# The second layer's conditioning product, moved from the attention input to the grouped attention

## The edit

The 24 conditioning blocks leave `attn_in`'s list and become a range "condition" of the weight stream, between `attn_in` and `attn_out`. A class with the hooks that `attention` already has for work beside it runs them during the grouped attention: of every four steps the first has no product, the second two, the third and fourth one each. The high and low splits, the loads, the copies of the rows and the transposes move with them. With work beside it, `attention` allocates one output accumulator in place of two.

```diff
-class ConditionBetween:
-    after = [4, 5, 6, 7, 9, 9, 10, 10, 12, 12, 13, 13, 15, 15, 16, 16, 18, 18, 19, 19, 21, 21, 22, 22]
...
+class ConditionBeside:
+    per, groups = 4, 6
...
+    def use(self, w, name):
+        self.w, self.name = w, name
+        self.first, self.end = w.ranges[name]
+        self.limit = w.split_limit(name)
+
+    def blocks_at(self, i):
+        g, s = divmod(i, self.per)
+        return [] if g >= self.groups else [[], [0, 1], [2], [3]][s] if s else []
+
+    def products(self, i):
+        return [self.per * (i // self.per) + j for j in self.blocks_at(i)]
+
+    def turned_at(self, i):
+        return i // self.per - 1 if i % self.per == 0 and 1 <= i // self.per <= self.groups else None
...
+    def sp(self, sp):
+        self.w.load_stage(sp, self.name)
+
+    def pe(self, pe, i):
+        g, w = self.turned_at(i), self.w
+        if g is not None:
             pe.wait_ge(self.kept, g + 1)
             for n in range(4):
+                ins = pe.transpose(self.acc[:, 4 * n:4 * n + 4], self.rows[:, g % 2, P * n:P * n + P], self.ident[0:4, 0:4])
             ins.then_inc(self.turned, 1)
+        for j in self.products(i):
+            b = self.first + j
+            if j % self.per == 0 and j:
+                pe.wait_ge(self.taken, j // self.per)
+            pe.wait_ge(w.split_done, b + 1)
+            condition_product(pe, self.acc[0:4, :], self.parts, w.blocks[b][2], w.view(w.high[b % w.splits], b),
+                              w.view(w.low[b % w.splits], b)).then_inc(self.product_done, 1)
+
+    def splits_after(self, i):
+        early = [self.first + self.w.splits - 1] if i == 0 else []
+        return early + [b for b in (self.first + j + self.w.splits for j in self.products(i)) if b < self.limit]
+
+    def act(self, act, i):
+        for b in self.splits_after(i):
+            self.w.make_high(act, b, self.first, self.product_done, lambda b: b - self.first + 1)
...
+    def dve_last(self, dve, i):
+        g = self.turned_at(i)
+        if g is not None:
             dve.wait_ge(self.turned, g + 1)
             dve.tensor_copy(self.columns[:, 4 * g:4 * g + 4, :], self.acc[:, 0:16].rearrange("p (n j) -> p n j", j=4)
                             ).then_inc(self.taken, 1)
+            if g == self.groups - 1:
+                dve.wait_ge(self.taken, self.groups)
+                condition(Chain(dve, self.own), dve, self.columns, *self.layer)
+        for b in self.splits_after(i):
+            self.w.make_low(dve, b)
+        if i % self.per == self.per - 1 and i // self.per < self.groups:
+            dve.wait_ge(self.product_done, i + 1)
+            dve.tensor_copy(self.rows[:, i // self.per % 2, :], self.acc[0:4, :]).then_inc(self.kept, 1)
...
-    return {"attn_in": between.among(blocks, weight_blocks(d["rec_ada_w"], 0, 3 * D, width=512)),
+    return {"attn_in": blocks, "condition": weight_blocks(d["rec_ada_w"], 0, 3 * D, width=512),
...
-            attention(nc, "attn_grouped", pairs, gated(gb, qb), c["ident"])
+            attention(nc, "attn_grouped", pairs, gated(gb, qb), c["ident"], beside=beside)
```

More of the change, by code:

```diff
@@ L434, in linear @@
 def linear(nc, name, w, x, lo, T, evict, kc=KD, engines="va", raw=None, after=None, before=None, save=None,
-           then=None, total=None, feed=None, aside=None, made=None, between=None):
+           then=None, total=None, feed=None, aside=None, made=None):
     b0, b1 = w.ranges[name]
@@ L444, in linear @@
         _, widths, ks = w.blocks[b]
-        if between is not None and b - b0 in between.at:
-            steps.append((b, 0, None))
-            continue
         steps += [(b, i, n0 + i) for i in range(len(widths))]
@@ L450, in linear @@
             n0 += len(widths)
-    done = {n: s + 1 for s, (_, _, n) in enumerate(steps) if n is not None}
+    done = {n: s + 1 for s, (_, _, n) in enumerate(steps)}
     count = {b: s + 1 for s, (b, _, _) in enumerate(steps)}
@@ L477, in linear @@
             aside.begin(st, followed)
-        if between is not None:
-            between.begin(st)
         block = st.block()
@@ L498, in _ @@
                 high, low = w.view(w.high[b % w.splits], b), w.view(w.low[b % w.splits], b)
-                if n is None:
-                    between.pe(pe, between.at[b - b0], ks, high, low).then_inc(product_done, 1)
-                    continue
                 if n >= slots and ks[0] == 0:
@@ L518, in _ @@
                     aside.pe(pe, n)
-                if between is not None and i == len(w.blocks[b][1]) - 1:
-                    between.turn(pe, b - b0)
             if total is not None:
@@ L593, in _ @@
                     w.make_low(dve, following.pop())
-                if between is not None:
-                    between.dve(dve, b - b0, product_done, count[b])
             if total is not None:
@@ L608, in _ @@
                 following = splits_after(b)
-                if between is not None:
-                    between.act(act, b - b0)
                 for n in finishes[b]:
@@ L1256, in begin @@
     def begin(self, st):
         self.acc = st.ps("condition", [P, BANK])
[L1258 to L1268, removed]
+        self.columns, self.rows = st.sb("condition_columns", [P, 24, 4]), st.sb("condition_rows", [4, 2, BANK])
@@ L1269, in turn @@
+        self.product_done, self.kept, self.turned, self.taken, self.own = (
+            st.sem("condition_" + n) for n in ("product_done", "kept", "turned", "taken", "own"))
+    def sp(self, sp):
[3 more added lines that the diff above has]
+        if g is not None:
             pe.wait_ge(self.kept, g + 1)
             for n in range(4):
-                ins = pe.transpose(self.acc[:, 4 * n:4 * n + 4], self.rows[g % 2][:, P * n:P * n + P], self.ident[0:4, 0:4])
+                ins = pe.transpose(self.acc[:, 4 * n:4 * n + 4], self.rows[:, g % 2, P * n:P * n + P], self.ident[0:4, 0:4])
@@ new lines, in splits_after, with dve_first @@
+    def splits_after(self, i):
[4 more added lines that the diff above has]
+            self.w.make_high(act, b, self.first, self.product_done, lambda b: b - self.first + 1)
+    def dve_first(self, dve, i):
+        pass
+    def dve_last(self, dve, i):
+        g = self.turned_at(i)
+        if g is not None:
@@ L2126, in pair_blocks, with attn_weights @@
             for k0 in (0, 4)]
-def attn_weights(d, between):
+def attn_weights(d):
     W = d["attn_w_in"]
@@ L2134, in attn_weights, with attn_layer @@
               + weight_blocks(W, 1024, 512) + weight_blocks(W, 2816, 512) + weight_blocks(W, 1536, 512))
-    return {"attn_in": between.among(blocks, weight_blocks(d["rec_ada_w"], 0, 3 * D, width=512)),
+    return {"attn_in": blocks, "condition": weight_blocks(d["rec_ada_w"], 0, 3 * D, width=512),
             "attn_out": weight_blocks(d["attn_w_out"], 0, D)}
-def attn_layer(nc, d, w, c, x, ctx, mod, gs, root, bias_rows, between):
+def attn_layer(nc, d, w, c, x, ctx, mod, gs, root, bias_rows, beside):
     with ExitStack() as keep:
@@ L2167, in attn_layer @@
                 bias_rows.stored.wait(engine)
-            between.rows = [ga[0:4, i, 0:BANK] for i in range(2)]
             def evict(e, n, ps):
@@ L2173, in evict @@
                 return copy_on(e, nc, outs[n][0], ps[:, 0:TT], outs[n][1])
-            linear(nc, "attn_in", w, *h, TT, evict, engines="vvvvvavavavavavavaaaaaaaaa", feed=feed, aside=norms,
-                   between=between)
+            linear(nc, "attn_in", w, *h, TT, evict, engines="vvvvvavavavavavavaaaaaaaaa", feed=feed, aside=norms)
+            beside.use(w, "condition")
         va, vb = sb("va", [P, 7, 512]), sb("vb", [P, 6, P])
@@ L4785, in program @@
             extra = [early.enter_context(nc.sbuf_tensor(f"first_w_extra{i}", [P, 1024], F32)) for i in range(4)]
-            between = ConditionBetween(parts, (v("rec_ada_b"), v("rec_norm"), *mods[1]), c["ident"])
+            beside = ConditionBeside(parts, (v("rec_ada_b"), v("rec_norm"), *mods[1]), c["ident"])
             w = WeightStream(nc, streams, "first_w", {
                 "adaln": weight_blocks(d["attn_ada_w"], 0, 3 * D, width=512),
-                **attn_weights(d, between), **rec_weights(d)}, deep=(extra, "adaln"))
+                **attn_weights(d), **rec_weights(d)}, deep=(extra, "adaln"))
             vectors = Ahead(nc, first, "vectors")
@@ L4805, in program @@
             c["q_gain"], c["k_gain"] = q_gain[:], v("k_gain")
-            attn_layer(nc, d, w, c, x, ctx, *mods[0], root[:], bias_rows, between)
+            attn_layer(nc, d, w, c, x, ctx, *mods[0], root[:], bias_rows, beside)
             w, h = rec_layer(nc, d, w, streams, c, v, x, ctx, *mods[1], root[:], second_stream, sums[:])
```

## The computation

```python
def adaln(cond, ada_w, ada_b):
    m = jax.nn.silu(cond) @ ada_w + ada_b          # [1, 1024] @ [1024, 3072], for latents and for context
    return jnp.split(m, 3, axis=-1)

def attn_layer(x, ctx, c, c_ctx, ...):
    shift, scale, gate = adaln(c, ada_w, ada_b)
    ...
    u = modulate(x, norm_g, shift[:, None], scale[:, None]) @ w_in     # 512 latent tokens
    uc = modulate(ctx, norm_g, shift_c, scale_c) @ w_in                # 256 context tokens
    ...
    o_a = neighbourhood_attention(...)
    o_b = blockwise_gqa(q_lat, k_lat, to_heads(vb, GQA_KV_HEADS), kb_c, vb_c)
    ...
def rec_layer(x, ctx, c, c_ctx, ..., ada_w, ada_b, ...):
    shift, scale, gate = adaln(c, ada_w, ada_b)      # "condition" below: rec_ada_w, needs only c and c_ctx
    shift_c, scale_c, gate_c = adaln(c_ctx, ada_w, ada_b)
```

## The kernel as it stood

| | us |
|---|---|
| median of 3 runs (lowest to highest) | 3046.36 (3045.29 to 3048.69) |
| the profiled execution: its own time, its span | 3044.82, 3043.0 |
| busy: PE, PEld, DVE, ACT | 2749.4, 2111.5, 1546.2, 1087.1 |
| window 126 to 342 us (most of attn_in): PE, DVE, ACT busy of 216.0 | 208.76, 82.99, 56.33 |
| window 380 to 451 us (long steps of attn_grouped): PE, DVE, ACT busy of 71.0 | 64.30, 30.75, 44.25 |

### Its profile

The page is one execution under the profiler, slowest core; times in us unless marked ns, Lnnn a source line. Parts: engine busy times, 40 slices in busy tenths (PEclk is TensorE's granted clock), DMA queues, the critical chain, the costliest instruction groups (busy, mean ns, idle before and its releaser), DMA issues. The chain is left out here.

```text
span 3043.0 us, 51685 instructions
## 1 busy us (share of the span) xinstructions
PE 2749.4 (90%) x22130; PEld 2111.5 (69%) x22130; DVE 1546.2 (51%) x2534; ACT 1087.1 (36%) x1977; POOL 135.2 (4%) x122
## 2 busy tenths in 40 slices
PE   5999888999988888869999989799997988899997
PEld 2777665778767776347887866566666866688876
DVE  6444347445546665674545244455745436455423
ACT  5322367433225553213222232555334133422222
POOL 0000000000012452000000000000000000000000
PEclk8999999999989998989999999899998999899998
DMA  8233200134200002202332223312220122233321
GB/s 270 63 105 117 68 7 2 49 110 135 70 1 4 5 4 74 88 8 88 99 97 90 87 75 113 96 53 71 76 90 12 55 91 69 73 93 90 97 87 66
DMA packets 221639, 224.27 MB, mean 74 GB/s; under 512 B 27361, under 2 KB 192737, under 8 KB 221346
## 3 DMA queue, kind: packets, MB, share of 16 engines
q1 hardware_dynamic: 221034, 219.60, 23.5%
q10 hardware_dynamic: 376, 1.37, 0.2%
HBM read 207.61 MB, written 12.80 MB: 72 GB/s over the span
## 5 line engine op out<-in xcount | busy, mean ns | idle before, releaser
L212 DVE TENSOR_TENSOR second_w_low<-second_w_raw,second_w_high 128x1024 fp32r<-128x1024 f32 (+1 forms) x236 | 282.8, 1199 | 551.2 <-ACT second_w_high L208 550.5
L208 ACT CAST second_w_high<-second_w_raw 128x1024 fp32r<-128x1024 f32 (+1 forms) x236 | 243.1, 1030 | 723.3 <-PE ffn_in_acc L233 247.6
L231 PE MATMUL ffn_in_acc<-ffn_h_high,second_w_high 128*128 128x512 f32 x704 | 279.6, 397 | 6.8 <-DVE ffn_h_low L716 6.2
L232 PE MATMUL ffn_in_acc<-ffn_h_low,second_w_high 128*128 128x512 f32 x704 | 277.3, 394 | 0.0
L233 PE MATMUL ffn_in_acc<-ffn_h_high,second_w_low 128*128 128x512 f32 x704 | 277.2, 394 | 0.0
L212 DVE TENSOR_TENSOR first_w_low<-first_w_raw,first_w_high 128x1024 fp32r<-128x1024 f32 x103 | 124.0, 1221 | 257.8 <-ACT first_w_high L208 257.8
L208 ACT CAST first_w_high<-first_w_raw 128x1024 fp32r<-128x1024 f32 x103 | 106.1, 1048 | 271.4 <-PE attn_in_acc L233 156.9
L231 PEld LDWEIGHTS ffn_in_acc<-ffn_h_high,second_w_high 128*128 128x128 f32 x704 | 133.3, 189 | 41.0 <-issue 8.3
L231 PE MATMUL attn_in_acc<-attn_h_high,first_w_high 128*128 128x256 f32 (+1 forms) x416 | 145.6, 350 | 16.6 <-DVE attn_h_low L417 9.4
L232 PEld LDWEIGHTS ffn_in_acc<-ffn_h_low,second_w_high 128*128 128x128 f32 x704 | 133.4, 189 | 29.8 <-issue 0.7
L233 PEld LDWEIGHTS ffn_in_acc<-ffn_h_high,second_w_low 128*128 128x128 f32 x704 | 133.3, 189 | 29.4
(11 more groups left out here) (845 smaller groups left out, 6125.6 us busy)
## 6 DMA issues: line engine op xcount, KB each, us to landing
second_w_raw<-in_ffn_w_gate SPq DMA_DIRECT2D x44, 512.0 KB, 3.8
second_w_raw<-in_ffn_w_up SPq DMA_DIRECT2D x44, 512.0 KB, 3.8
second_w_raw<-in_ffn_w_down SPq DMA_DIRECT2D x40, 512.0 KB, 3.4
first_w_raw<-in_rec_w_in SPq DMA_DIRECT2D x33, 512.0 KB, 4.0
first_w_raw<-in_rec_ada_w SPq DMA_DIRECT2D x24, 512.0 KB, 4.8
second_w_raw<-in_w_in SPq DMA_DIRECT2D x24, 512.0 KB, 3.8
second_w_raw<-in_w_branch_gate SPq DMA_DIRECT2D x24, 512.0 KB, 3.9
first_w_raw<-in_attn_w_in SPq DMA_DIRECT2D x22, 512.0 KB, 3.9
```

The lines of the kernel that those rows point to most:

```text
L208: act.copy(self.view(self.high[b % self.splits], b), self.view(self.raw[self.ring[b]], b)).then_inc(self.high_done, 1)
L212: dve.tensor_tensor(self.view(self.low[b % self.splits], b), self.view(self.raw[self.ring[b]], b), self.view(self.high[b % self.splits], b ...
L231: pe.matmul(out, sh, mh, start=(first and j == 0), stop=False)
L232: pe.matmul(out, sh, ml, start=False, stop=False)
```

## Timing with the edit

New time over old: 1.008, so slower.

| | before | changed |
|---|---|---|
| median of 7 runs, us (lowest to highest) | 3047.02 (3033.28 to 3050.06) | 3073.3 (3057.41 to 3077.05) |
| ratio to before, 95% interval | | 1.008 (1.0065 to 1.0095) |
| the profiled execution: its own time, its span | 3044.82, 3043.0 | 3075.79, 3074.0 |
| attn_in: first product to first transpose of the values | 73.6 to 357.3 | 73.7 to 321.7 |
| grouped attention: its first score to the first score of the next attention | 363.4 to 476.6: 113.2 | 327.9 to 502.3: 174.4 |

The change made the kernel slower, by 0.8%, about 25 us. The page of the changed kernel hardly shows it: the busy time of TensorE is nearly the same, and only the fifth slice of its row, 307 to 384 us, tells where to look: 6 tenths there, 8 in the page of before.

The account below looks back on a forecast made before the run. TensorE sets the pace in the attention input; in the grouped attention no engine is full, but new work stands in line. Sum: 3046 - 36 + 41 + 12, about 3063; predicted 3062 us, between 3048 and 3074.

Parts of the forecast that it names:

- The gain in the attention input: Attention input: 36 us won, from ten pairs of conditioning blocks (27), four single blocks (about 4), six turns with waits (about 5).
- The wait behind the tables: Grouped attention, second step: the fifth conditioning block queues behind the neighbourhood tables and ScalarE stands still, 12 us more, once.
- The step that was off: Tables fill the DMA queue until 386.5 us; ScalarE wants the fifth block near 374, stands still until about 387.
- The loop: Grouped attention: new work stands in line ahead of the loop's work instead of in idle time, 41 us more in all.
- Four steps: Grouped attention: each four steps take an estimated 6.5 us more, 26 us for the four long groups.
- the terms listed: Grouped attention: one split costs 1.3 us, two 2.4, the copy of the rows 0.7, the last turn's delay by products 1.3.
- the step with two splits: Grouped attention: two splits cost 2.4 us; two products ahead of the weighing delay the last turn by another 1.3.
- The steps with one split: Grouped attention: one split costs 1.3 us, as VectorE's low part stands before the maxima; copying the rows costs 0.7.
- The two short groups and the end of the stage: Grouped attention: the two short groups, with less slack, cost 15 us more.
- The products on TensorE: Grouped attention: two products on TensorE (1.9 us) ahead of the weighing delay the last turn by 1.3 us.
- The strongest way to the other side: Loads not held up by tables, splits mostly fit idle time: attention grows only 20 us, time 3030; chance of faster 0.08.

## Review

### Why the prediction was right, and where its sizes were off

The forecast was a kernel slower by 16 us, 3062 in a range of 3048 to 3074. It came out slower by about 25, 3073.3, just inside the upper end of the range. The main cause of the loss is that the work taken out of the attention input was put in the way of the grouped attention's loop, and that its weights had to queue with other loads: the attention input became 35.6 us shorter, the grouped attention 61.2 us longer (113.2 to 174.4).

**The gain in the attention input, put at 36 us:** right, 35.6. It was read from starts, not from busy time: two conditioning blocks held TensorE for 2.73 us, of which 1.14 us was a wait for the next low part (the half of a block's split that VectorE computes), because two cheap blocks in a row used up the split buffers. That wait, 11.6 us in ten times, went with them, and it was a third of the gain.

**The wait behind the tables, put at 12 us:** right in kind, too small. The tables are those of the neighbourhood attention, loaded on the same queue. ScalarE stood still for 16.5 us, and with three weight blocks put ahead of the tables the stage was 18.5 us shorter. The step that was off took the tables to be done as soon after the stage's start as before, and the block to be there then: 23.6 us. In the changed kernel the block was there 27.7 us after the start. The blocks moved in part beside the tables: the rate came to the steady 193 to 197 GB/s of blocks alone only at 354 us, 26 us after the start. That the tables themselves took longer for it is a reading of this row, not tested by itself. The forecast also left out what the wait does to TensorE: while it had nothing to do for 15 us its granted clock fell to 0.50, the lower of its two levels (1.2 GHz), and it went on at that level for some 8 us of work behind the wait (0.50 from 357 to 361 us, 0.55 from 361 to 366); with the wait gone the whole stretch had 1.00.

**The loop, put at 41 us:** 42.7 us, measured with the wait taken away. The mechanism was right: no engine of the loop is full, but each works in order, and the new work stood ahead of what the loop waits for. The test of it is the kernel in which VectorE makes the low parts one step later, behind the maxima: the same instructions, 15.9 us less in the stage, and 3035.47 us, faster than the kernel before (ratio 0.9959, 0.9944 to 0.9975). With the low parts ahead of the maxima and the wait gone it was slower (1.0029, 1.0014 to 1.0044). So, once the wait is gone, the place of this one kind of instruction decides the sign.

That the sum came so near is in part luck, since its parts were off in both directions. Four steps were put at 6.5 us (the terms listed add up to 7.0), 26 for the four long groups; these cost 21.2: the first 2.6, the two steady ones 5.9 each (27.07 against 21.16), the last 6.8. In a steady group the step with two splits was put at 3.7 us and cost 4.40: about 2.55 for the low parts, since with these moved behind the maxima it took 7.99 in place of 10.55, and about 1.85 for the products, by which VectorE waits longer for the finish of the group. The steps with one split were put too high, 1.3 against 0.71, and 2.0 against 1.33 where the rows are copied too. The step without a product gives some of the loss back (4.50 us from maxima to maxima against 5.03 before). The two short groups and the end of the stage were put at 15 us and cost 21.5. There the loop also lost clock: with the wait taken away the granted clock was 0.80 from 434 to 483 us, and 1.00 in the same steps before the change:

```profile
451.00:478.00 27.00, 21.10 (x186) 13.22 (x184) 11.93 (x28) 13.24 (x49) 0.00 (x0) 1.00 0.01 2
```

The products on TensorE were rightly taken as the smaller part: with nearly all of them left out the stage was 5.0 us shorter.

**The strongest way to the other side**, that the loads pass freely and the splits fit the idle time, did not happen, but it was near: with the first loads put ahead of the tables and the low parts a step later the kernel was 12.6 us faster than before, against the 16 that it named. It needed two edits that the change did not have.

**The single output accumulator** cost nothing that shows: alone in the kernel before, the long steps from the fourth on kept their 67.6 us, and the 1.6 us by which the stage was longer lie ahead of them. With both edits 27 us of the stage's growth are left. A steady long group still takes 2.8 us more than before (23.9 against 21.2), of which 1.8 is the products' delay of the finish. How the rest divides between the copies, the high parts on ScalarE, the wait of 7.9 us for a load that came back, and the clock stays open, as does whether the clock alone gave back the 3 us that were missing when the products were left out.

### What to carry to other kernels

Idle time on an engine is room for new work only behind the instruction that the loop waits for, not ahead of it: before moving work into a loop of several engines, mark in the timeline where each engine's idle time lies and put the new instruction at its start. Ask which queue will carry the moved loads and what already stands in it at that moment. And judge what leaves a stage by the interval between the starts around it: a cheap block that uses up a shared ring of buffers costs its own time and a wait.

### What was not expected of the hardware

The granted clock of TensorE fell with the wait for the load: it was 0.57 on average in the 24 us that held the wait for the load and 1.00 in the same stretch without it. It also fell when TensorE was given less work: 0.67 in place of 0.83 from 450 to 470 us, and 0.86 in place of 1.00 in a step that took 7.05 us in place of 6.35. Taking work from an engine that is not full gave back less than the work's own time: by the starts in the steady steps about 19 us of products were left out (an estimate, 3.1 us in each of six groups), and the stage became 5.0 us shorter.
